# First tile and middle of a hybrid decoder layer: raw weights in the place of their low parts, other PSUM banks, another order

## The chip, the cores and the metric

The kernel runs on the 8 cores of one Trainium2 chip. The metric is the device time of one execution, in microseconds, taken on the slowest core. Each core computes the output of its own 256 tokens of a sequence of 2048, and for that it recomputes the recurrent state from the start of the sequence.

## The reference, cut to what matters

```
u = rmsnorm(x, pre_mix_gain)                      # 2048 tokens x 1024
rg_x, rg_gate, q, k, v, o, i, f = split(u @ w_in) # 6 x 512 columns, and 4 + 4
xc   = causal_conv4(rg_x)
r, i_ = sigmoid(xc @ gate_r), sigmoid(xc @ gate_i)         # 8 diagonal blocks
a    = exp(-8 * r * softplus(-lam))
h_rg = scan(h -> a * h + sqrt(1 - a^2) * (i_ * xc))
y_rg = rmsnorm(h_rg * gelu(rg_gate))
k    = silu(causal_conv4(k));  q likewise
log_f = log_sigmoid(f + b)                        # forget gates of 4 heads
C, n, m = chunkwise matrix state of 4 heads from k, v, i, log_f
y_ml = headRMSNorm(sigmoid(o) * (q C) / max(|q n|, exp(-m)))
x    = x + rmsnorm(concat(y_rg, y_ml) @ w_out)
x    = x + rmsnorm(relu(rmsnorm(x) @ w_up)^2 @ w_down)
```

All of it is float32. A product is made of three passes of TensorE: each operand is split in a high part (rounded to the short format fp32r by ScalarE) and a low part (what is left, by VectorE), and high x high, high x low and low x high are summed.

## The kernel before, in words

The sequence is cut into 8 tiles of 256 tokens (`NT`), the last being the core's own (`OWN`). For each tile TensorE (PE) does six jobs: 0 and 1 (`X_JOB`) project to the channels of the recurrence, 2 and 3 (`K_JOB`) to the keys, 4 and 5 (`V_JOB`) to the values of two chunks of 128 tokens. Between the jobs stand the small products of the same or the tile before: `gate_sums` and `gates_to_tokens` (input and forget gates), `spread_rstd` (the norm's factors), `decay_sums` (sums of the forget gates `lf`), `state_terms` (keys x values), `recurrence_gates(t, g)` (the gates r and i of channel group g), `keys_to_tokens` (transposes), `largest_to_rows` and `spread_stabiliser`. The order of every engine's instructions is written out by hand, each engine works its list strictly in order, and semaphores tie the lists together. So an instruction that waits holds up everything behind it on its engine.

VectorE (DVE) takes the projections out of PSUM (`convolve`, which counts `proj_taken`), does three of four taps of the convolution (`taps`), the forget gates of tile 1 and later (`forget_gates`, 15 short operations, which ends in `lf_made`), `state_update`, the scan (`recurrence`), and all low parts (`low_of(i)` for piece i of the weights, `low_of_xc`, `low_of_x`). ScalarE (ACT) makes the high parts (`high_of_w`), the first tap (`first_tap`), and all functions. GpSimd (POOL) makes the high part of `xc` (`high_of_xc`) and, in tile 0 only, a logarithm for the forget gates (`first_forget_gates`, a chain of 23 short operations), since in tile 0 VectorE has the low parts of the first weights to make.

The first tile is different because its weights only arrive: w_in comes in pieces of 512 KB, 4 each for x, k and v (pieces 0 to 11, `PREFIX_W`). Piece i goes to one of four raw buffers, so piece i + 4 can be loaded only when the low part of piece i is made (`w_split`). `first_features` and `first_tokens` walk a job by pieces, two banks at a time.

The middle is the stretch after the last tile: the core's own queries, gates and outputs, then the product with w_out in its 8 pieces (24 to 31), whose last four are for the mLSTM heads. `head_totals` and `head_outputs` norm the heads, `heads_to_channels` transposes them (PE), `high_of_ml` and `low_of_ml` split them. After the middle comes the MLP.

The lines that set the order on TensorE in and after the first tile are these:

```
                first_features(0, "x")
                gate_sums(0)
                spread_rstd(0)
                gates_to_tokens(0)
                first_features(2, "k")
                decay_sums(0)
```

Of the kernel before, what the change touches and what calls it, by code (L numbers as in the profile page):

```python
# [23 lines left out]
P = 128  # L24
# [9 lines left out]
NG = 4  # L34
# [61 lines left out]
def build(nc, a, out):  # L96
    with ExitStack() as ctx:
# [44 lines left out]
        first_raw = [at(f"first_raw{i}", "X1", [P, D], F32, i * KB4) for i in range(SLOTS)]  # L142
# [106 lines left out]
        bc_ps = st_ps[:, 0:TS]  # L249
        gate_ps = sm[:, 272:304].rearrange("p (c n) -> p c n", c=NCH)  # L250
# [43 lines left out]
        def raw_slot(i):  # L294
            if in_x0(i):
                return g_raw[i - G_FIRST]
            return (first_raw if i < PREFIX_W else late_raw)[turn(i) % SLOTS]

        def raw_of(i):
            t = raw_slot(i)  # L300
            return t[:].rearrange("p (k n) -> p k n", n=512) if i < N_IN else t[:]
# [14 lines left out]
        with nc.Block() as block:  # L316

            @block.sync
            def _(sp):
# [9 lines left out]
                def load_w(i):  # L329
# [5 lines left out]
                    if in_x0(i):  # L335
                        sp.dma_start(raw_slot(i)[:], src).then_inc(sem(f"g_in{i - G_FIRST}"), 16)
                        return
                    if G_FIRST + G_ONLY <= i < G_FIRST + G_ONLY + SLOTS:
                        sp.wait_ge(sem("w_split"), i - SLOTS - G_ONLY + 1)
                    elif i >= SLOTS and i not in range(PREFIX_W, PREFIX_W + SLOTS):  # L340
# [13 lines left out]
                for i in range(PARTS):  # L354
                    ks = slice(i * PART_K, (i + 1) * PART_K)
                    sp.dma_start(raw[:, ks, :], a["xw"][0, :, ks, :]).then_inc(sem(f"first_x_in{i}"), 16)
                    load_w(i)
                sp.dma_start(consts[:], a["consts"]).then_inc(sem("consts_in"), 16)
                sp.dma_start(wif_raw[:], a["wif"]).then_inc(sem("wif_in"), 16)
                load_tokens(0)  # L360
                sp.dma_start(valid[:], a["valid"]).then_inc(sem("valid_in"), 16)
                sp.dma_start(gbias[:], a["gbias"].partition_broadcast(P)).then_inc(sem("valid_in"), 16)
                load_w(4)
                load_w(5)
                sp.dma_start(gate_raw[:], a["gate_w"]).then_inc(sem("gate_w_in"), 16)
                load_w(6)
                load_w(7)
                load_tokens(1)
                load_x(1)
                for i in range(V_FIRST, PREFIX_W):  # L370
                    load_w(i)
                for t in range(2, NT):
# [28 lines left out]
            def _(pool):  # L401
                pool.wait_ge(sem("gate_w_in"), 16)
                nc.gpsimd.tensor_copy(gate_hi[:], gate_raw[:]).then_inc(sem("gate_w_split"), 1)
                pool.wait_ge(sem("gate_w_split"), 1)
                nc.gpsimd.tensor_tensor(gate_lo[:], gate_raw[:], gate_hi[:].bitcast(F32), ALU.subtract).then_inc(sem("gate_w_split"), 1)
# [19 lines left out]

                def first_forget_gates():
                    pool.wait_ge(sem("z_inverse"), 1)
                    cols = slice(0, lam_cols.stop)
                    log1p(*(z[:, cols] for z in (log_z, log_s, log_t, log_o)))
# [10 lines left out]

                pool.wait_ge(sem("valid_in"), 32)
# [8 lines left out]
            def _(pe):  # L450
# [6 lines left out]
                def bank_of(n):  # L457
                    if n >= 3:
# [1582 lines left out]
```

## Time and profile before

| | |
|---|---|
| time, median of 3 runs | 640.91 us (640.42 to 640.94) |
| the profiled execution's own time | 640.28 us |
| its span on the slowest core (core 0) | 638.3 us (the 8 cores: 635.3 to 638.3) |
| PE busy | 606.8 us, 95% |
| DVE busy | 473.7 us, 74% |
| ACT busy | 352.9 us, 55% |
| POOL busy | 20.9 us, 3% |
| share of PE in the chain that ended last | 84% |

An engine's busy time says how long it had an instruction in work. The granted clock is the share of full speed that TensorE was given; 1.00 is 2.4 GHz and 0.50 is 1.2 GHz. All instants below are microseconds from the start of the span of core 0.

### The profile page before, as it was taken

To read this page: it belongs to the slowest core of one execution; us is meant where nothing else is said; L and a number is where in the kernel's file an instruction comes from. 1 tells how busy PE (TensorE), PEld (TensorE's weight loads), DVE (VectorE), ACT (ScalarE), POOL (GpSimd) and SP (SyncE) were. 2 spreads that over 40 slices of the span, in tenths; PEclk is the share of its full clock that TensorE was granted. 3 is DMA by queue.
4 is the path that set the end of the run, shared out by engine and by line. 5 is a ranking of instruction groups with operands and counts; after the bars stand their busy time and mean duration, and the time that the engine had idled before them with its cause. 6 is when DMAs were issued, how large, how long until landed. Compare 5 with 4: busy or idle time off the path is not lost.

```text
span 638.3 us, 10650 instructions; the slowest of 8 cores (635.3 to 638.3 us)
## 1 busy us (share of the span) xinstructions
PE 606.8 (95%) x3903; PEld 542.4 (85%) x3903; DVE 473.7 (74%) x1067; ACT 352.9 (55%) x656; POOL 20.9 (3%) x42
## 2 busy tenths in 40 slices
PE   3697999999999999999999999989899999999996
PEld 3696898998998989989989979868788888888884
DVE  3679788787696796876986989889975666665564
ACT  4587458357465483573662876665455444554432
POOL 0250000000000000000000000000000000000000
PEclk9877999999999999999999999998999999999999
DMA  8970111011110110110016122385465555455511
GB/s 222 335 229 0 68 67 68 1 68 68 67 67 1 68 68 1 67 68 2 1 37 196 67 68 67 111 239 213 145 218 196 188 183 176 185 195 198 194 70 66
DMA packets 18635, 72.54 MB, mean 114 GB/s; under 512 B 2580, under 2 KB 2580, under 8 KB 16536
## 3 DMA queue, kind: packets, MB, share of 16 engines
q1 hardware_dynamic: 18584, 71.87, 33.9%
q8 instruction: 31, 0.51, 0.3%
q14 instruction: 20, 0.16, 0.1%
HBM read 70.81 MB, written 1.05 MB: 113 GB/s over the span
## 4 chain that ended last, share of the span: by engine, by line
PE 84%; DVE 9%; ACT 3%; DMA 2%; issue 2%; SPq 1%; DVEq 0%; ACTq 0%
PE ps L454 60%; PE ps L751 8%; PE ps L752 4%; PE ps L512 2%; PE ps L629 2%; PE ps L562 2%; DMA first_raw<-w_in 2%; PE ps L615 1%; DVE wo_lo L1322 1%; DVE qc L1561 1%; DVE wg_lo L1322 1%; DVE wk_lo L1322 1%; ACT on_junk L1117 0%; PE ps L549 0%; DVE h_t L1506 0%
## 5 line engine op out<-in xcount | busy, mean ns | idle before, releaser
L751 PE MATMUL ps<-v_hl,up_hi 128*128 128x512 f32 x240 | 85.7, 397 | 0.0
L1179 ACT ACTIVATE up_hi<-late_raw 128x1024 fp32r<-128x1024 f32 x32 | 34.0, 1061 | 70.2 <-PE ps L454 69.4
L752 PE MATMUL ps<-v_hl,up_lo 128*128 128x256 f32 x240 | 67.3, 280 | 0.0
L454 PE MATMUL ps<-x_hi,wx_hi 128*128 128x256 f32 x224 | 64.1, 286 | 0.0
L454 PE MATMUL ps<-x_lo,wx_hi 128*128 128x256 f32 x224 | 62.9, 281 | 0.0
L454 PE MATMUL ps<-x_lo,wk_hi 128*128 128x256 f32 x224 | 62.9, 281 | 0.0
L454 PE MATMUL ps<-x_hi,wk_hi 128*128 128x256 f32 x224 | 62.8, 280 | 0.0
L454 PE MATMUL ps<-x_hi,wx_lo 128*128 128x256 f32 x224 | 62.7, 280 | 0.0
L454 PE MATMUL ps<-x_hi,wk_lo 128*128 128x256 f32 x224 | 62.7, 280 | 0.0
L929 ACT ACTIVATE xc<-xbuf,par 128x256 f32<-128x256 f32 x32 | 17.5, 594 | 71.1 <-DVE xbuf L1355 71.1
L1741 DVE TENSOR_TENSOR ff_lo<-ff_sq,ff_hi 128x256 fp32r<-128x256 f32 x32 | 13.6, 425 | 56.3 <-ACT ff_hi L1201 56.1
L751 PEld LDWEIGHTS ps<-v_hl,up_hi 128*128 128x128 f32 x240 | 45.1, 188 | 10.8
L454 PE MATMUL ps<-dn_hi,ff_hi 128*128 128x512 f32 x128 | 51.0, 399 | 1.3 <-DVE ff_lo L1741 1.3
L454 PE MATMUL ps<-wv_hi,x_hi 128*128 128x512 f32 x128 | 52.2, 407 | 0.0
L454 PE MATMUL ps<-wv_lo,x_hi 128*128 128x512 f32 x128 | 51.0, 399 | 0.0
L454 PE MATMUL ps<-wv_hi,x_lo 128*128 128x512 f32 x128 | 50.7, 396 | 0.0
L454 PE MATMUL ps<-dn_hi,ff_lo 128*128 128x512 f32 x128 | 50.3, 393 | 0.0
L454 PE MATMUL ps<-dn_lo,ff_hi 128*128 128x512 f32 x128 | 50.0, 391 | 0.0
L1355 DVE TENSOR_TENSOR xbuf<-ps,rstd_bc 128x512 f32<-128x512 f32 x32 | 22.1, 692 | 37.3 <-issue 34.5
L752 PEld LDWEIGHTS ps<-v_hl,up_lo 128*128 128x128 f32 x240 | 45.3, 189 | 1.1
L454 PEld LDWEIGHTS ps<-x_hi,wx_hi 128*128 128x128 f32 x224 | 42.1, 188 | 0.2
L454 PEld LDWEIGHTS ps<-x_lo,wx_hi 128*128 128x128 f32 x224 | 42.2, 188 | 0.0
(323 smaller groups left out, 1696.0 us busy)
## 6 DMA issues: line engine op xcount, KB each, us to landing
late_raw<-w_up SPq DMA_DIRECT2D x32, 512.0 KB, 3.5
late_raw<-w_down SPq DMA_DIRECT2D x32, 512.0 KB, 4.4
x_tok<-xt SPq DMA_DIRECT2D x8, 1024.0 KB, 6.1
x_raw<-xw SPq DMA_DIRECT2D x7, 1040.0 KB, 5.5
first_raw<-w_in SPq DMA_DIRECT2D x12, 512.0 KB, 8.9
late_raw<-w_in SPq DMA_DIRECT2D x9, 512.0 KB, 3.5
late_raw<-w_out SPq DMA_DIRECT2D x8, 512.0 KB, 4.7
g_raw<-w_in SPq DMA_DIRECT2D x3, 512.0 KB, 13.0
```

The costliest lines, as they stand in the source:

```text
L454: ins = nc.tensor.matmul(out_, w, x, start=(start and z == 0), stop=(stop and z == len(pairs) - 1))
L512: ins = nc.tensor.matmul(at_, w, x, start=(c == 0 and z == 0 and blk % 2 == 0), stop=(c == KT - 1 and z == 2), skip_group_check=True)
L562: ins = nc.tensor.matmul(grow_ps, wif[:, k, :], x[b][:, k, HIST:], start=(k == 0 and z == 0), stop=(k == KT - 1 and z == 1))
L615: ins = nc.tensor.transpose(kt_ps[:, i:i + P], tk[:, p, j, c * P:(c + 1) * P], ident)
L629: ins = nc.tensor.matmul(st_ps[:, j * HE:(j + 1) * HE], ktok[:, p, c, j, :], vk[:, t % 2, c, 2 * p + j, :], start=(c == 0), stop=(c == NCH ...
L751: nc.tensor.matmul(bank, up_hi[f % RING][:, c, :], v_hl[:, c, :], start=(c == 0), stop=False)
L752: ins = nc.tensor.matmul(bank[:, 0:TS], up_lo[f % RING][:, c, :], v_hl[:, c, 0:TS], start=False, stop=(c == KT - 1))
L929: nc.scalar.activation(dst[:, p, j, :], xbuf[:, pair, j, 1:1 + TS], ACT.Identity, scale=col(w, g), bias=col(b, g)).then_inc(sem("tap0_x" i ...
L1179: nc.scalar.activation(up_hi[f % RING][:], raw_slot(i)[:].rearrange("p (k n) -> p k n", n=P), ACT.Copy).then_inc(sem("up_high"), 1)
L1322: ins = nc.vector.scalar_tensor_tensor(out=lo[:, j, :], in0=raw_of(i)[:, j, :], scalar=gain_of(i, j), in1=hi[:, j, :].bitcast(F32), op0=AL ...
L1355: nc.vector.tensor_tensor(xbuf[:, pair, :, HIST:], unit[n % 3].rearrange("p (j n) -> p j n", j=2), rstd_bc[:, t % 2, HIST:].unsqueeze(1).b ...
L1741: nc.vector.tensor_tensor(ff_lo[f % 3][:], ff_sq[f % 2][:], ff_hi[f % 3][:].bitcast(F32), ALU.subtract).then_inc(sem("ff_lo"), 1)
```

## The change

First tile:

- The raw pieces 0 to 11 are loaded into the upper half of the region of their own weight, where the low part will stand (`w_raw`), and the low part is written over them. Their loads no longer wait for low parts, only for the piece four before to have landed. The order of the loads is changed: pieces 4 to 11 and the gates' weights stand ahead of the second tile's x.
- Keys' features go to other banks (`other_bank`: job 3 to the bank of the key transposes; jobs 1 and 2 of tile 1, numbers 7 and 8, to the two banks of `recurrence_gates`). So the keys' features of tile 0 no longer wait for a bank that VectorE must empty, and `recurrence_gates(1, g)` now wait for `proj_taken` 8 and 9.
- TensorE's order: `spread_rstd(0)` and `gates_to_tokens(0)` stand in the middle of the keys' features, `decay_sums(0)` inside the values; jobs 0, 1 and 2 of tile 1 are interleaved with the last small products of tile 0, and `state_terms(0, 0)` stands behind job 2 of tile 1.
- ScalarE makes the high parts of pieces 8 to 11 ahead of the first tap; VectorE's order is new, with the two scans of tile 0 (`recurrence(0, p)`) moved into tile 1; the decay rates move from VectorE to POOL and the low part of the gates' weights from POOL to VectorE.

Middle: on VectorE `head_totals` and `head_outputs` stand ahead of `low_of(29)` and the last three pieces alternate with `low_of_ml`; on ScalarE `head_roots` stands ahead of `high_of_w(29)`; `gained_residual(1)` stands ahead of `gain_mix(0, 1)`.

```
-        first_raw = [at(f"first_raw{i}", "X1", [P, D], F32, i * KB4) for i in range(SLOTS)]
+        w_raw = {u: at(f"w{u}_raw", place, [P, KT, 512], F32, 16384) for u, place in zip("xvk", "ABC")}
...
+        other_bank = {3: kt_ps, JOBS + 1: ri_ps[0], JOBS + 2: ri_ps[1]}
...
+                    if i < PREFIX_W:
+                        if i >= SLOTS:
+
+                            sp.wait_ge(sem(f"w_in{i % SLOTS}"), 16 * (i // SLOTS))
+                        sp.dma_start(raw_of(i).rearrange("p k n -> p (k n)"), src).then_inc(sem(f"w_in{i % SLOTS}"), 16)
+                        return
...
                 def bank_of(n):
-                    if n >= 3:
-
-                        pe.wait_ge(sem("proj_taken"), n - 2)
-                    return unit[n % 3]
+                    if n in (JOBS + 1, JOBS + 2):
+                        pe.wait_ge(sem("ri_taken"), n - JOBS + 2)
+                    elif n > 3:
+
+                        pe.wait_ge(sem("proj_taken"), 1 if n == JOBS else n - 2)
+                    return bank_at(n)
...
+                        if n and c == KT // 2:
+                            spread_rstd(0)
+                            gates_to_tokens(0)
...
+                    if t == 1:
+                        pe.wait_ge(sem("proj_taken"), JOBS + 2 + g % 2)
...
                 first_features(0, "x")
                 gate_sums(0)
-                spread_rstd(0)
-                gates_to_tokens(0)
                 first_features(2, "k")
-                decay_sums(0)
-                recurrence_gates(0, 0)
-                recurrence_gates(0, 1)
+                for g in range(NG):
+                    recurrence_gates(0, g)
+                first_tokens(4)
+                job(1, 0)
                 largest_to_rows(0)
-                recurrence_gates(0, 2)
-                recurrence_gates(0, 3)
-                first_tokens(4)
+                job(1, 1)
                 spread_stabiliser(0)
                 keys_to_tokens(0, 0)
                 spread_rstd(1)
                 gate_sums(1)
                 keys_to_tokens(0, 1)
+                gates_to_tokens(1)
+                job(1, 2)
                 for t in range(1, NT):
                     own = t == OWN
-                    job(t, 0)
-                    state_terms(t - 1, 0)
-                    gates_to_tokens(t)
-                    job(t, 1)
-                    job(t, 2)
+                    if t > 1:
+                        job(t, 0)
+                        state_terms(t - 1, 0)
+                        gates_to_tokens(t)
+                        job(t, 1)
+                        job(t, 2)
+                    else:
+                        state_terms(0, 0)
                     decay_sums(t)
...
+                for t in range(1, NT):
                     own = t == OWN
                     convolve(t, 0)
                     gate_values(t)
-                    if t:
-                        state_update(t - 1, 0)
+                    if t == 1:
+                        recurrence(0, 0)
+                    state_update(t - 1, 0)
                     taps(t, 0)
                     convolve(t, 1)
...
+                    forget_gates(t)
                     low_of_xc(t, 0)
                     taps(t, 1)
+                    if t == 1:
+                        recurrence(0, 1)
                     convolve(t, 2)
...
                 low_of(28)
-                low_of(29)
                 head_totals()
                 head_outputs()
+                low_of(29)
+                low_of_ml(0)
                 low_of(30)
+                low_of_ml(1)
                 low_of(31)
-                for h in range(NG):
-                    low_of_ml(h)
+                low_of_ml(2)
+                low_of_ml(3)
```

The change moves instructions, so three places of the engines' lists are shown. In them x_hi_82 and x_lo_84 are tile 1's x, wk the keys' weights, a `[waits ...]` names the semaphores that an instruction waits for, and L454 of before is L476 of after (the same product). TensorE before, where job 2 of tile 1 ends: the decay sums (L576, wait for `lf_made`) follow directly.

```order
L454 MATMUL ps<-x_lo_84,wk_hi 128x256
L454 MATMUL ps<-x_hi_82,wk_lo 128x256
L576 MATMUL ps<-lf,consts 128x8 [waits lf_made]
L578 MATMUL ps<-lf,consts 128x4
L581 MATMUL ps<-consts,lf 4x1 x2
L629 MATMUL ps<-vk,ktok 128x129 [waits rstd_copied,vk_n_made,state_made,proj_taken,ktok_made]
L629 MATMUL ps<-vk,ktok 128x129 x3
L454 MATMUL ps<-xc_hi,gate_hi 128x256 [waits xc_split,ri_taken]
```

The same place of after: the first `state_terms` (L662, first pair) now stands between job 2 and the decay sums (L605).

```order
L476 MATMUL ps<-x_lo_84,wk_hi 128x256
L476 MATMUL ps<-x_hi_82,wk_lo 128x256
L662 MATMUL ps<-vk,ktok 128x129 [waits vk_n_made,rstd_copied,proj_taken,ktok_made]
L662 MATMUL ps<-vk,ktok 128x129 x3
L605 MATMUL ps<-lf,consts 128x8 [waits lf_made]
L607 MATMUL ps<-lf,consts 128x4
L610 MATMUL ps<-consts,lf 4x1 x2
L662 MATMUL ps<-vk,ktok 128x129 [waits rstd_copied,vk_n_made,state_made,proj_taken,ktok_made]
L662 MATMUL ps<-vk,ktok 128x129 x3
L476 MATMUL ps<-xc_hi,gate_hi 128x256 [waits proj_taken,xc_split,ri_taken]
```

What moved: before, jobs 1 and 2 of tile 1 (96 products) stood between the first `state_terms` and the decay sums; now nothing does, and the gates' products have one more wait, for `proj_taken`.

VectorE in tile 1, after, from the state update to the second part of `recurrence`: `state_update(0, 0)` (L1508, waits for `st_mm` of that first `state_terms`), the taps (L1404), `convolve(1, 1)` (L1387), and the forget gates from L1337 on, whose middle rows are left out.

```order
L1508 SCALAR_TENSOR_TENSOR state<-state,s_old,ps 128x129 [waits s_old_made,st_mm,dve_step]
...
L1404 SCALAR_TENSOR_TENSOR xc<-xbuf,par,xc 128x256 [waits dve_step] x4
L1383 COPY xbuf<-xbuf 128x2x4
L1387 TENSOR_TENSOR xbuf<-ps,rstd_bc 128x2x256 [waits rstd_copied,proj_done,front_made]
L1337 TENSOR_SCALAR log_t<-log_z 128x8 [waits fz_made]
...
L1445 TENSOR_SCALAR lf<-lf,valid 128x8 [waits dve_step]
L1416 TENSOR_TENSOR xc_lo<-xc,xc_hi 128x512 [waits xc_high]
...
L1532 SCALAR_TENSOR_TENSOR bv<-bv,valid,ti 128x512 [waits ix_made,sb_made]
L1536 SCALAR_TENSOR_TENSOR h_t<-av,carry,bv 128x256 [waits dve_step]
L1536 SCALAR_TENSOR_TENSOR h_t<-av,carry,bv 128x256
L1539 COPY carry<-h_t 128x2 [waits h_made]
```

Before, the list was the same from the state update to the low part of `xc` and held no scan here; the scans (L1532 to L1539) stood in tile 0.

ScalarE around the first tap of tile 0, before: the norm's factors (L913), the first tap (L929), and only then more weights.

```order
L949 ACTIVATE gate_rows<-ps 16x256 [waits gate_mm]
L913 ACTIVATE rstd_bc<-ps 128x256 [waits bc_mm]
L929 ACTIVATE xc<-xbuf,par 128x256 [waits front_made,proj_taken]
L929 ACTIVATE xc<-xbuf,par 128x256
L955 ACT_TABLE_LOAD
L955 ACTIVATE log_z<-fa 128x8 [waits fa_made]
```

ScalarE after, at the same place (L946 the norm's factors, L928 the high parts, L962 the first tap):

```order
L946 ACTIVATE rstd_bc<-ps 128x256 [waits bc_mm]
L928 ACTIVATE wv_hi<-wv_raw,par 128x512 [waits w_in0]
...
L928 ACTIVATE wv_hi<-wv_raw,par 128x512 [waits w_in3]
L928 ACTIVATE wv_hi<-wv_raw,par 128x512
L962 ACTIVATE xc<-xbuf,par 128x256 [waits front_made,proj_taken]
L962 ACTIVATE xc<-xbuf,par 128x256
```

Eight high parts of the values' weights have moved in between the norm's factors and the first tap.

## Rows read from the trace of the kernel before

**Rows 1.** Stretches: length, busy (count) of PE, PEld, DVE, ACT, POOL, clock, DMA.

```profile
25.40:32.60 7.20, 1.20 (x8) 0.72 (x6) 6.68 (x10) 2.94 (x6) 3.77 (x2) 0.71 0.98 334
68.60:91.40 22.80, 22.17 (x186) 21.49 (x186) 16.82 (x54) 9.62 (x17) 0.61 (x1) 1.00 0.19 68
91.40:116.00 24.60, 24.60 (x167) 21.80 (x166) 20.75 (x53) 16.79 (x35) 0.61 (x1) 1.00 0.13 44
116.00:366.00 250.00, 250.00 (x1873) 234.08 (x1872) 194.38 (x542) 137.41 (x271) 7.37 (x12) 1.00 0.16 54
```

**Rows 2.** PE in tile 0: start, length, line, operands, idle before and releaser.

```profile
32.67 0.58 PE L512 MATMUL ps<-x_hi,wk_hi 128*128 128x256 f32 x1 [4.24 <-DVE xbuf L1355]
...
52.28 0.58 PE L454 MATMUL ps<-xc_hi,gate_hi 128*128 128x256 f32 x1 [3.13 <-ACT ti L975]
...
55.88 0.63 PE L454 MATMUL ps<-wv_hi,x_hi 128*128 128x512 f32 x1
```

**Rows 3.** The stretch after PE's wait in tile 0, columns as in rows 1.

```profile
32.67:38.59 5.92, 5.92 (x27) 5.92 (x28) 5.68 (x19) 5.89 (x10) 1.67 (x3) 0.50 0.59 221
```

**Rows 4.** ScalarE, high parts of pieces 8 to 11.

```profile
40.69 5.00 ACT L895 ACTIVATE wv_hi<-first_raw,par 128x512 fp32r<-128x512 f32 x8
```

**Rows 5.** The page's data rate in 40 slices of 15.96 us.

```profile
GB/s 222 335 229 0 68 67 68 1 68 68 67 67 1 68 68 1 67 68 2 1 37 196 67 68 67 111 239 213 145 218 196 188 183 176 185 195 198 194 70 66
```

**Rows 6.** VectorE in tile 0: keys' weights' low parts twice, the taps between.

```profile
26.62 5.18 DVE L1322 SCALAR_TENSOR_TENSOR wk_lo<-first_raw,par,wk_hi 128x512 fp32r<-128x512 f32 x4 [0.35 <-ACT wk_hi L895]
...
33.75 2.47 DVE L1372 SCALAR_TENSOR_TENSOR xc<-xbuf,par,xc 128x256 f32<-128x256 f32 x6
...
37.28 2.67 DVE L1322 SCALAR_TENSOR_TENSOR wk_lo<-first_raw,par,wk_hi 128x512 fp32r<-128x512 f32 x4
```

**Rows 7.** POOL: gates' low part, first and last step of the forget gates' chain.

```profile
27.26 2.66 POOL L405 TENSOR_TENSOR gate_lo<-gate_raw,gate_hi 128x1024 fp32r<-128x1024 f32 x1
...
37.45 0.58 POOL L417 TENSOR_TENSOR log_s<-log_z,log_t 128x12 f32<-128x12 f32 x1 [0.48 <-DVE log_t L1421]
...
46.19 0.61 POOL L439 CAST xc_hi<-xc 128x512 fp32r<-128x512 f32 x1
```

**Rows 8.** PE in tile 1: decay sums, first and last product of a gate group.

```profile
91.38 0.28 PE L576 MATMUL ps<-lf,consts 128*128 128x8 f32 x2
...
92.90 0.36 PE L454 MATMUL ps<-xc_hi,gate_hi 128*128 128x256 f32 x1
...
93.58 0.28 PE L454 MATMUL ps<-xc_hi,gate_lo 128*128 128x256 f32 x1
```

**Rows 9.** VectorE: two scans' starts, state update, forget gates, next low part.

```profile
72.96 0.74 DVE L1502 SCALAR_TENSOR_TENSOR bv<-bv,valid,ti 128x512 f32<-128x512 f32 x1
...
75.37 0.75 DVE L1502 SCALAR_TENSOR_TENSOR bv<-bv,valid,ti 128x512 f32<-128x512 f32 x1
...
81.22 0.73 DVE L1478 SCALAR_TENSOR_TENSOR state<-state,s_old,ps 128x129 f32<-128x129 f32 x2
...
85.95 0.69 DVE L1355 TENSOR_TENSOR xbuf<-ps,rstd_bc 128x512 f32<-128x512 f32 x1 [1.54 <-issue]
86.56 0.16 DVE L1305 TENSOR_SCALAR log_t<-log_z 128x8 f32<-128x8 f32 x1
...
89.55 0.68 DVE L1384 TENSOR_TENSOR xc_lo<-xc,xc_hi 128x512 fp32r<-128x512 f32 x1
```

**Rows 10.** Middle, ScalarE: high part of piece 29.

```profile
426.01 1.04 ACT L890 ACTIVATE wout_hi<-late_raw 128x1024 fp32r<-128x1024 f32 x1
```

**Rows 11.** Middle, VectorE: low part of piece 29, two takings of the mix.

```profile
427.08 1.22 DVE L1319 TENSOR_TENSOR wout_lo<-late_raw,wout_hi 128x1024 fp32r<-128x1024 f32 x1 [1.82 <-ACT wout_hi L890]
...
439.57 0.75 DVE L1673 SCALAR_TENSOR_TENSOR h<-ps,rho,both_gains 128x512 f32<-128x512 f32 x1 [0.36 <-ACT junk L1141]
...
442.30 0.75 DVE L1673 SCALAR_TENSOR_TENSOR h<-ps,rho,both_gains 128x512 f32<-128x512 f32 x1 [0.55 <-ACT junk L1141]
```

**Rows 12.** Middle, PE: the transposes of the heads.

```profile
430.65 1.51 PE L699 MATMUL ps<-consts,on 128*128 128x128 f32 x8 [2.23 <-DVE on L1644]
```

More of the change, by code:

```diff
@@ L401, in _ @@
             def _(pool):
[L402 to L405, printed above, removed]
                 steps = 0
@@ L995, in _ @@
                 nc.scalar.activation(wif[:, :, 0:8], wif_g[:], ACT.Copy).then_inc(sem("wif_split"), 1)
+                high_of_w(4)
                 square_tokens(0)
-                nc.scalar.activation(table_junk[:], eps_col[:], ACT.Sqrt)
                 root_of_x(0)
-                for i in range(4, 6):
+                high_of_w(5)
+                high_of_w(6)
+                copy_gates(0)
+                high_of_w(7)
+                copy_rstd(0)
+                for i in range(V_FIRST, PREFIX_W):
                     high_of_w(i)
-                copy_gates(0)
-                copy_rstd(0)
                 for t in range(NT):
@@ L1007, in _ @@
                     gate_exp(t)
-                    if t == 0:
-                        for i in range(6, V_FIRST):
-                            high_of_w(i)
-                    if not own:
+                    if t and not own:
                         square_tokens(t + 1)
                     first_tap(t, 1)
-                    if t == 0:
-                        for i in range(V_FIRST, PREFIX_W):
-                            high_of_w(i)
-                    elif not own:
+                    if t and not own:
                         high_of_x(t + 1)
@@ L1253, in _ @@
                 head_squares(1)
-                high_of_w(N_IN + 5)
                 head_roots()
-                for i in range(N_IN + 6, N_SMALL):
+                for i in range(N_IN + 5, N_SMALL):
                     high_of_w(i)
@@ L1793, in _ @@
                 nc.vector.tensor_tensor(wif[:, :, 8:16], wif_g[:], wif[:, :, 0:8].bitcast(F32), ALU.subtract).then_inc(sem("wif_split"), 1)
+                low_of(4)
+                low_of(5)
                 dve.wait_ge(sem("consts_in"), 16)
                 inverse_rms(0)
-                low_of(4)
-                low_of(5)
+                low_of(6)
+                low_of(7)
+                convolve(0, 0)
                 dve.wait_ge(sem("valid_in"), 32)
-                for t in range(NT):
+                gate_values(0)
+                taps(0, 0)
+                convolve(0, 1)
+                inverse_of_z(gate_cols, "fz_made")
+                dve.wait_ge(sem("gate_w_split"), 1)
+                nc.vector.tensor_tensor(gate_lo[:], gate_raw[:], gate_hi[:].bitcast(F32), ALU.subtract).then_inc(sem("gate_w_split"), 1)
+                low_of_xc(0, 0)
+                taps(0, 1)
+                convolve(0, 2)
+                low_of(8)
+                low_of_xc(0, 1)
+                low_of(9)
+                low_of(10)
+                low_of(11)
+                low_of_x(1)
+                convolve(0, 3)
+                taps(0, 2)
+                token_weights(0)
+                taps(0, 3)
+                stabiliser(0)
+                gated_input(0, 0)
+                k_silu(0, 0)
+                gated_input(0, 1)
+                k_silu(0, 1)
+                inverse_rms(1)
+                key_weights(0)
+                weighted_values(0, 0)
+                weighted_values(0, 1)
+                for t in range(1, NT):
                     own = t == OWN
@@ L1830, in _ @@
                         low_of(12)
-                    if t == 0:
-                        low_of(10)
-                        low_of(11)
-                    elif not own:
+                    else:
                         low_of_x(t + 1)
```

105 lines of the change are left out of this document (52 added, 53 removed).

## The prediction

> **What bounds the kernel now.** I read the busy time by stretches first, to find where TensorE (PE) has slack. From 68.6 us on it has next to none: 24.60 us busy of 24.60 in the rest of tile 1, 250.00 of 250.00 in tiles 2 to 7 [rows 1]. Whatever makes tile 2 start later or earlier shifts the end by as much. Then I read PE's rows one by one where it is not full. In tile 0 it works from 10 us on and waits three times: it has 1.20 us of work in the 7.20 us from 25.40 [rows 1], since the keys' features wait 4.24 us for VectorE to empty a bank [rows 2], and 3.13 us at the third group of gates for ScalarE [rows 2]. Each wait costs more than itself: for 5.92 us after the first the granted clock is 0.50, that is 1.2 GHz [rows 3]. The third place is the middle, where PE waits 2.23 us for the normed heads [rows 12].
>
> **The change, part by part.** I walk the new lists with the old durations.
>
> 1. Keys' features start at once. Their two banks are free, their first piece is loaded earlier, and the norm's factors come later. They start at 25.4 instead of 32.67 [rows 2], +7.3 us in hand, at full clock. Twelve products take about 1.4 us (six from 92.90 to the start of the last at 93.58, 0.68 plus one spacing [rows 8]); the 96 take 11.3 us and the two small ones inside about 1, so PE is done with them at 37.7.
>
> 2. What PE meets then is the gates of tile 0, and the way to them has become longer. The norm's factors are spread in the middle of the keys, at 25.4 + 5.6 = 31.0, which takes some 1.1 us with ScalarE's copy (an estimate: PE does this and the gates' transposes in the 1.20 us of its busy time from 25.40 [rows 1]): 32.1. ScalarE then makes the eight high parts of pieces 8 to 11, 5.00 us [rows 4]: 37.1. Are the pieces there? Up to the last of them 9.33 MB are asked for (12 pieces of 512 KB, x 1.04 MB, and the small tensors). The first two slices of the page moved 222 and 335 GB/s x 15.96 us = 8.89 MB by 31.9 us, so the last lands near 34 [rows 5], before ScalarE wants it. Only now come the first tap, 0.6 us to its first half, VectorE's taps, 2.5 us [rows 6], the second `convolve`, 0.8, and the inverse, 0.4: the forget gates' chain on POOL starts at 41.4 against 37.45. From there to the high part of `xc` took 8.74 us, and 0.6 for that part itself [rows 7]; with 0.7 for its low part the third group of gates starts at 51.8, against 52.28 [rows 2]. PE has waited some 5 us before the first group (43.2) and 6 before the third. The fourth follows at once, since ScalarE has taken the first two by then, and the values start at 51.8 + 2 x 1.3 (at 1.2 GHz) = 54.4 against 55.88 [rows 2]. Of 7.3 us in hand 1.5 are left. Bounds: 4 if POOL's chain needs 6 us beside an idle VectorE, -1 if the last piece lands 2 us late.
>
> 3. From the values to job 2 of tile 1. The products are the same; the decay sums lie inside the values (0.6), the gates' transposes wait about 0.4 for ScalarE, and the clock comes back after as much work as before. Before, PE was at the decay sums of tile 1 at 91.38 [rows 8]; now it is there, all other work done, at 90.4: 1 us ahead.
>
> 4. The new stall, on which the forecast rests. The first `state_terms` now stands right in front of the decay sums. VectorE waits in `state_update(0, 0)` for it, and behind that stand the taps, `convolve(1, 1)` and the forget gates, whose result `lf` the decay sums want. Their length: 0.7 (81.22, to the taps) + 2.4 (taps, [rows 6]) + 0.8 (the copy ahead and 85.95 to 86.56) + 3.0 (86.56 to 89.55) = 6.9 us [rows 9]. Before, two jobs of 5.7 us covered it. No earlier end of tile 0 helps, since the chain starts at PE's own product. So the decay sums start at 90.4 + 6.9 + 0.1 = 97.4, 6.0 us later than before. Queued behind them on PE are the second `state_terms`, all gates of tile 1 and job 3.
>
> 5. A second one right behind. The second group of gates now needs the bank of job 2, which `convolve(1, 2)` empties. Ahead of that on VectorE stand 0.6 (low part), 2.4 (taps), 2.4 (the moved scan: 75.37 less 72.96 [rows 9]) and 0.8: 6.2 us after 97.4, so 103.6. PE has 2 to 4 us of work meanwhile. Before, that group started at about 93.6 (last product of the first at 93.58 [rows 8]): 10.0 us late.
>
> 6. The clock. After such waits it was at 1.2 GHz for 5.92 us [rows 3]; six more us of work at half speed cost 3.0. Bounds 1.5 and 4.5. Tile 1 ends 13.0 us late. VectorE's queue behind `convolve(1, 2)` is as it was in relation to PE, so nothing more is lost, and nothing is given back in 250 full us [rows 1].
>
> 7. Everything else in tile 0 I cost at nothing: the memsets, biases and the inverse for the decay rates run before the first x lands, the table load of the square root runs while ScalarE waits for it, the removed waits of SyncE only move loads earlier, and the low part of the gates' weights (1.2 us on VectorE, by the row of that size [rows 11]) is in the sum of 2 only as work ahead of the first group at 43.2. If that cover were gone, each would cost its own 0.2 to 1.3 us.
>
> 8. Middle. ScalarE's 1.04 us [rows 10] and VectorE's 1.22 [rows 11] of piece 29 leave the way to the transposes, which can start 2.1 us earlier, by nearly all of the 2.23 us that PE waits [rows 12]. Piece 29 is next and its successors alternate with the heads' low parts, each ready before PE's three products of 0.7 us reach it. But VectorE's work after the heads' low parts (both gains, 3.7 us) starts as before; what it gives is its two idle spells of 0.36 and 0.55 us [rows 11] and the swap of `gained_residual(1)` with a piece of 0.6. I take 1.6; bounds 0 and 3.4 (the wait, and a clock that stays up).
>
> A rule that speaks against this change: POOL and VectorE work at once in two new places. In the trace four low parts take 5.18 us [rows 6] while POOL's 2.66 us subtraction runs beside them [rows 7], and the next four 2.67 us without it [rows 6]: 2.5 us lost. The Trainium skill (SBUF — State Buffer, section "SBUF: two separate sides") says that these two engines share one pair of ports, an exclusive lock that one instruction holds to its end; the trace agrees. By that, the decay rates' chain on POOL at 5 to 13 us, beside VectorE's first low parts, could push PE's first product from 10.1 by one or two of POOL's short steps, 0.3 to 0.6 us, and the moved subtraction takes one such block away.
>
> **Sum.** +13.0 in tile 1 (which holds the 1 us of gain before it) and -1.6 in the middle: +11.4. The profiled execution took 640.28 us for a span of 638.3; the new one gives 651.7, and beside the median of 640.91, 652.3. I say 652.0.
>
> **Rivals.**
> - Slower by 9 to 14 us, as above: 0.66. Speaks for it: the two waits follow from the order alone.
> - Tile 0 gives back more: POOL's chain is short (6 us instead of 8.7, VectorE being idle half of it) and the clock recovers early. Then the values start 2.7 us earlier and the clock costs 1.5 less: +7, 647.5 us. In the rows the chain's first step takes 0.58 us beside a busy VectorE. Against it: VectorE has five pieces of work in that window. Chance 0.13.
> - More is lost: the last piece lands late, the clock falls in the keys too or stays low through all of tile 1's small products, POOL's lock holds the start. 2 + 2 us: 656. Chance 0.12.
> - The other side: faster. It needs PE not to wait at the decay sums of tile 1, one mechanism: VectorE must be through with the forget gates when job 2 ends. It decides at 6.9 us of chain against the 0 us of cover. With the cover whole, items 4 to 6 fall away and 1 + 1.6 us of gain would stand: 638.3 us. The order of the lists speaks against it. Chance 0.06.
> - The change does nothing in sum: tile 0 saves about 10 us, as its waits and slow stretches together hold, and the stalls take them. 641. PE would have to run from 37.7 into the gates without a wait, while ScalarE's list has 5.00 us of high parts before the first tap. Chance 0.03.
>
> **How the numbers follow.** The time is that of the first case. Its own range is 649.5 to 655. Eight times in ten needs parts of the neighbours on both sides: 647 to 656.5. A change of 0.2%, 1.3 us, is about what a measurement of this kernel can tell from none. Faster 0.06, same 0.03, slower 0.91.
>
> **What would show it.** PE's keys' features start near 25.5 with no wait (item 1). The first taps of `xc` start near 37.7 (2). The values start near 54.4 (2). The wait of the first decay product of tile 1, releaser VectorE's `lf`, is near 7 us (4). The second group of gates waits 3 us for `xbuf` (5). The granted clock is 0.50 for some us after it (6). Tile 2 starts near 129 instead of 116. The wait ahead of the heads' transposes is below 0.3 us (8). The forecast is wrong if PE's wait in front of the decay sums is short, or if tile 0 ends more than 4 us earlier than 1 us ahead.

## The result, and the profile after

The changed kernel takes 650.05 us (median of 4 runs, 649.46 to 650.6) against 640.92 us before (4 runs): ratio 1.0141 [1.0127, 1.0155], 9.1 us slower. In the profiled executions the slowest core went from 638.3 to 648.3 us, +10.0. Some executions are several per cent longer, with a lower clock on one die; every figure here is from the others.

Stretches of core 2, the slowest, cut as in [rows 1]: length, busy (count) of PE, PEld, DVE, ACT, POOL, clock, DMA.

```profile
25.40:37.70 12.30, 12.30 (x105) 11.97 (x104) 7.25 (x17) 8.20 (x15) 1.25 (x1) 1.00 1.00 325
37.70:54.40 16.70, 6.12 (x31) 5.68 (x31) 12.73 (x27) 11.07 (x21) 8.01 (x22) 0.78 0.12 47
...
91.40:116.00 24.60, 16.73 (x101) 15.89 (x102) 21.71 (x62) 11.52 (x22) 1.68 (x2) 0.79 0.18 65
...
128.00:378.00 250.00, 250.00 (x1871) 233.87 (x1869) 194.24 (x542) 137.48 (x272) 7.39 (x12) 1.00 0.17 54
```

PE is now full in the keys' features, where it had 1.20 us of work in 7.20, and from 128 us on it is as full as before. In between it has 10.6 us without work behind the keys and 7.9 us in the tile 1 stretch that was full in [rows 1] (1.2 us of the wait for `lf` lie ahead of it). The waits say for whom (us in all, times, longest):

```profile
PE ps L476 <- DVE xc_lo L1416: 10.6, 2, 5.3
PE ps L605 <- DVE lf L1445: 7.1, 1, 7.1
PE ps L476 <- DVE xbuf L1387: 2.0, 1, 2.0
```

PE's rows at those places (start, length, operands, idle before and releaser), with the first product of the kernel and of the keys' features:

```profile
10.49 0.58 PE L539 MATMUL ps<-x_hi,wx_hi 128*128 128x256 f32 x1 [10.49 <-DVE wx_lo L1354]
...
26.35 0.29 PE L539 MATMUL ps<-x_hi,wk_hi 128*128 128x256 f32 x1
...
43.99 0.55 PE L476 MATMUL ps<-xc_hi,gate_hi 128*128 128x256 f32 x1 [5.26 <-DVE xc_lo L1416]
...
52.21 0.55 PE L476 MATMUL ps<-xc_hi,gate_hi 128*128 128x256 f32 x1 [5.32 <-DVE xc_lo L1416]
...
89.78 0.39 PE L662 MATMUL ps<-vk,ktok 128*128 128x129 f32 x2
97.25 0.60 PE L605 MATMUL ps<-lf,consts 128*128 128x8 f32 x2 [7.08 <-DVE lf L1445]
...
103.76 0.36 PE L476 MATMUL ps<-xc_hi,gate_hi 128*128 128x256 f32 x1 [2.02 <-DVE xbuf L1387]
```

The keys' features start with no wait (32.67 behind 4.24 us before, [rows 2]); the third group of gates starts at 52.21, where it started at 52.28. So the 6.3 us of earlier start were gone by then. The two last rows are the new stalls. What VectorE did in them:

```profile
90.27 0.73 DVE L1508 SCALAR_TENSOR_TENSOR state<-state,s_old,ps 128x129 f32<-128x129 f32 x2 [1.55 <-PE ps L662]
90.92 2.46 DVE L1404 SCALAR_TENSOR_TENSOR xc<-xbuf,par,xc 128x256 f32<-128x256 f32 x6
...
93.50 0.69 DVE L1387 TENSOR_TENSOR xbuf<-ps,rstd_bc 128x512 f32<-128x512 f32 x1
94.10 0.16 DVE L1337 TENSOR_SCALAR log_t<-log_z 128x8 f32<-128x8 f32 x1
...
96.96 0.23 DVE L1445 TENSOR_SCALAR lf<-lf,valid 128x8 f32<-128x8 f32 x1
97.10 0.69 DVE L1416 TENSOR_TENSOR xc_lo<-xc,xc_hi 128x512 fp32r<-128x512 f32 x1
97.70 2.46 DVE L1404 SCALAR_TENSOR_TENSOR xc<-xbuf,par,xc 128x256 f32<-128x256 f32 x6
100.08 0.74 DVE L1532 SCALAR_TENSOR_TENSOR bv<-bv,valid,ti 128x512 f32<-128x512 f32 x1
100.86 1.62 DVE L1536 TENSOR_TENSOR_SCAN h_t<-av,carry,bv 128x256 f32<-128x256 f32 x2
...
102.92 0.69 DVE L1387 TENSOR_TENSOR xbuf<-ps,rstd_bc 128x512 f32<-128x512 f32 x1
```

VectorE waits for PE's `state_terms` (1.55 us, the bracket of the first row) and then has no idle spell up to 103.6, while PE idles: the two take turns. The chain that ended last (start, length, what) gives the price. After, then before:

```profile
111.99 6.97 PE ps L476 x36
...
128.16 5.66 PE ps L476 x48
```

```profile
116.49 5.66 PE ps L454 x48
```

The x48 is the first job of tile 2: 11.67 us late. The middle gives 1.7 back. Its eight transposes now follow the products ahead of them directly (compare [rows 12]), and a wait of 1.5 us for the gained residual (`h1g`) has appeared behind, ahead of the MLP:

```profile
440.14 1.09 PE L732 MATMUL ps<-consts,on 128*128 128x128 f32 x8
```

```profile
PE ps L757 <- DVE h1g L1706: 1.5, 1, 1.5
```

11.67 less 1.7 is the 10.0 of the spans.

### The profile page after: what moved, and what is told of

It reads as the page before. It is cut to its first block, busy times and chain, and to the rows that moved or that the text cites. A ratio compares the mean times of both kernels' runs of the same rounds, so it can differ in the third digit from the quotient of the medians.

```text
span 648.3 us, 10668 instructions; the slowest of 8 cores (646.0 to 648.3 us)
## 1 busy us (share of the span) xinstructions
PE 607.3 (94%) x3903; PEld 543.0 (84%) x3903; DVE 472.9 (73%) x1066; ACT 353.8 (55%) x656; POOL 24.1 (4%) x62
## 4 chain that ended last, share of the span: by engine, by line
PE 79%; DVE 10%; issue 1%; ACT 1%; DVEq 0%; POOL 0%
PE ps L476 59%; PE ps L784 8%; PE ps L785 4%; PE ps L662 2%; PE ps L591 2%; PE ps L648 1%; DVE wo_lo L1354 1%; DVE qc L1581 1%; DVE h_t L1536 1%; DVE xc L1404 1%; DVE wg_lo L1354 1%; DVE wout_lo L1351 0%; PE ps L772 0%; DVE dn_lo L1740 0%; PE ps L578 0%
## 5 line engine op out<-in xcount | busy, mean ns | idle before, releaser
L476 PE MATMUL ps<-x_hi,wx_hi 128*128 128x256 f32 x224 | 64.0, 286 | 0.0
L476 PE MATMUL ps<-x_hi,wk_hi 128*128 128x256 f32 x224 | 63.7, 284 | 0.0
L476 PE MATMUL ps<-x_lo,wk_hi 128*128 128x256 f32 x224 | 63.6, 284 | 0.0
L476 PE MATMUL ps<-x_hi,wk_lo 128*128 128x256 f32 x224 | 63.3, 283 | 0.0
L476 PE MATMUL ps<-x_lo,wx_hi 128*128 128x256 f32 x224 | 62.9, 281 | 0.0
L476 PE MATMUL ps<-x_hi,wx_lo 128*128 128x256 f32 x224 | 62.7, 280 | 0.0
L962 ACT ACTIVATE xc<-xbuf,par 128x256 f32<-128x256 f32 x32 | 17.5, 594 | 65.7 <-DVE xbuf L1387 65.7
L476 PE MATMUL ps<-dn_hi,ff_hi 128*128 128x512 f32 x128 | 51.0, 399 | 1.3 <-DVE ff_lo L1761 1.3
L476 PE MATMUL ps<-wv_hi,x_hi 128*128 128x512 f32 x128 | 52.1, 407 | 0.0
L476 PE MATMUL ps<-wv_lo,x_hi 128*128 128x512 f32 x128 | 50.9, 398 | 0.0
L476 PE MATMUL ps<-wv_hi,x_lo 128*128 128x512 f32 x128 | 50.5, 394 | 0.0
L476 PE MATMUL ps<-dn_hi,ff_lo 128*128 128x512 f32 x128 | 50.3, 393 | 0.0
L476 PE MATMUL ps<-dn_lo,ff_hi 128*128 128x512 f32 x128 | 50.0, 391 | 0.0
L1387 DVE TENSOR_TENSOR xbuf<-ps,rstd_bc 128x512 f32<-128x512 f32 x32 | 22.2, 692 | 36.3 <-issue 31.6
L962 ACT ACTIVATE kc<-xbuf,par 128x256 f32<-128x256 f32 x32 | 17.5, 595 | 52.1 <-DVE xbuf L1387 52.1
L476 PEld LDWEIGHTS ps<-x_lo,wk_hi 128*128 128x128 f32 x224 | 43.0, 192 | 0.0
```

The source lines that it names most:

```text
L476: ins = nc.tensor.matmul(out_, w, x, start=(start and z == 0), stop=(stop and z == len(pairs) - 1))
L962: nc.scalar.activation(dst[:, p, j, :], xbuf[:, pair, j, 1:1 + TS], ACT.Identity, scale=col(w, g), bias=col(b, g)).then_inc(sem("tap0_x" i ...
L1387: nc.vector.tensor_tensor(xbuf[:, pair, :, HIST:], bank_at(n).rearrange("p (j n) -> p j n", j=2), rstd_bc[:, t % 2, HIST:].unsqueeze(1).br ...
```

## The experiments

They were timed in three groups, each against the kernel before in the same runs. "Under the changed kernel" compares medians of two groups; by the ratios to before the differences come out 0.1 to 0.7 us smaller. Rows are those of each run's slowest core, and line numbers shift by a few from kernel to kernel.

**The middle alone** (the kernel before, with the changed order in the middle).

```diff
                 low_of(28)
-                low_of(29)
                 head_totals()
                 head_outputs()
+                low_of(29)
+                low_of_ml(0)
...
-                gain_mix(0, 1)
                 gained_residual(1)
+                gain_mix(0, 1)
```

> The kernel before with the middle part of the change alone. Theory: the middle is worth 1.6 to 1.7 us by itself (the step into the MLP came 1.7 us closer to the end of tile 1 in the trace of after), so 639.2 us against 640.9, and PE's 2.23 us wait ahead of the heads' transposes falls under 0.3 us. Rival: what PE gains at the transposes is given back in front of the MLP, 640.9 us.

The high part of piece 29 on ScalarE also stands behind the roots, as in the whole change.

Measured: 639.01 us, ratio 0.9971 [0.996, 0.9983], 1.7 us faster than the 640.7 of before in the same runs. The 2.2 us wait of before ahead of the transposes is gone, and the new wait for `h1g` is there:

```profile
PE ps L724 <- DVE h1g L1685: 1.5, 1, 1.5
```

**The first tile alone** (the changed kernel, with the middle of before, all three of its edits undone).

```diff
-                head_totals()
-                head_outputs()
                 low_of(29)
+                head_totals()
+                head_outputs()
```

> The changed kernel with the middle of the kernel before, so the first tile's part of the change alone. Theory (the two parts are far apart and PE is full between them, so they add): 1.7 us above the changed kernel, about 651.7 us. Rival (the middle's gain depends on when tile 7 ends): 650.0 or 653 us.

Measured: 651.90 us, ratio 1.0171 [1.0157, 1.0185], 11.0 us above the 640.87 of before. Less 1.7 that makes 9.3; the whole change gave 9.1. The two parts add.

**The way to the gates of tile 0.** ScalarE makes one of the four high parts, then the first tap, and the others behind the taps.

```diff
                 copy_rstd(0)
-                for i in range(V_FIRST, PREFIX_W):
-                    high_of_w(i)
+                high_of_w(V_FIRST)
                 for t in range(NT):
                     first_tap(t, 0)
                     gate_exp(t)
+                    if t == 0:
+                        high_of_w(V_FIRST + 1)
...
                     first_tap(t, 1)
+                    if t == 0:
+                        high_of_w(V_FIRST + 2)
+                        high_of_w(V_FIRST + 3)
```

> The kernel after, with ScalarE's first tap of tile 0 moved ahead of three of the four high parts of the values' pieces. Theory: the 5.00 us of high parts are what holds the gates of tile 0, through the forget gates' chain on POOL; the first tap comes 3.6 us earlier, the values start near 50.8 instead of 54.3, and the whole shift reaches the end: 646.5 us against 650.1. Rival: PE's waits in tile 0 hang on the loads or on something else, so no more than 1 us: 649 to 650.1.

Measured: 646.03 us, ratio 1.0084 [1.0065, 1.0102], 4.0 us under the changed kernel. The waits in tile 0 fell from 10.6 to 8.3 us, those in tile 1 are the same to a tenth:

```profile
PE ps L476 <- DVE xc_lo L1420: 8.3, 2, 6.6
PE ps L605 <- DVE lf L1449: 7.1, 1, 7.1
PE ps L476 <- DVE xbuf L1391: 2.0, 1, 2.0
```

The third group of gates starts at 48.24 instead of 52.21, 4.0 us earlier. Of that 2.3 are the waits, 1.25 are the first two groups, which now run at full clock (1.65 us for 2.90), and 0.4 is PE being through with the keys earlier. So an earlier end of tile 0 goes straight to the end of the kernel and shortens neither stall, as a chain that starts at PE's own product must.

**Forget gates first.** VectorE makes the forget gates of tile 1 ahead of the state update and the scans.

```diff
                     if t == 1:
-                        recurrence(0, 0)
-                    state_update(t - 1, 0)
+                    if t > 1:
+                        state_update(t - 1, 0)
                     taps(t, 0)
                     convolve(t, 1)
                     forget_gates(t)
+                    if t == 1:
+                        state_update(0, 0)
+                        recurrence(0, 0)
...
                     convolve(t, 2)
+                    token_weights(t)
+                    if t == 1:
+                        recurrence(0, 1)
```

> The kernel after, with VectorE's list of tile 1 alone changed: the forget gates ahead of the state update of tile 0, and the two scans of tile 0 behind them and behind the third convolution. Theory: the two waits of TensorE in tile 1 are the loss; the decay sums come 4.6 us earlier (wait 2.5 us instead of 7.1), the second group of gates 4.3 us earlier, time 645.7 us, down to 644 if the clock stays up. Rival: the loss of after sits in tile 0 (loads, banks, order there) and the waits in tile 1 only absorb it; then the time stays near 650.

Measured: 646.48 us, ratio 1.0092 [1.0079, 1.0106], 3.6 us under the changed kernel, 0.8 less than expected.

```profile
92.31 0.39 PE L605 MATMUL ps<-lf,consts 128*128 128x8 f32 x2 [2.49 <-DVE lf L1445]
...
99.30 0.55 PE L476 MATMUL ps<-xc_hi,gate_hi 128*128 128x256 f32 x1 [1.61 <-DVE xbuf L1387]
```

The long wait fell from 7.08 to 2.49 us, and the second group of gates starts 4.46 us earlier (99.30 for 103.76). But its first product takes 0.55 us, as at 1.2 GHz, where it took 0.36, and the chain's row of 36 products behind it starts only 3.61 us earlier (108.38 for 111.99). The granted clock in 96 to 110 us is 0.69; it took 0.85 us.

**Useless products in the waits.** 48 products ahead of the decay sums and 20 ahead of the second group of gates, into a free bank. Nothing of the computation changes.

```diff
                         state_terms(0, 0)
+                        filler(48)
                     decay_sums(t)
...
                     recurrence_gates(t, 0)
+                    if t == 1:
+                        filler(20)
                     recurrence_gates(t, 1)
```

> The kernel after with 48 products of no use put in TensorE's first wait of tile 1 (5.6 us of 7.1) and 20 in its second (2.3 us); the result is the same, their output is overwritten. Theory: the clock that falls in these waits costs 1.6 us (products from 105.0 to 108.4 us ran at 1.2 GHz); with the array kept busy it does not fall: 648.5 us. Rival 1: the forecast's size for it, 3.0 us: 647. Rival 2: the wait ends by VectorE alone and the clock costs nothing: 650.1. If the fillers come to stand in the way, it gets slower.

Measured: 648.43 us, ratio 1.0126 [1.011, 1.0143], 1.6 us under the changed kernel (1.0 by the ratios, whose intervals overlap, so the trace has to settle it). The granted clock in 104 to 109 us, here and in the changed kernel:

```profile
104.00:109.00 5.00, 5.00 (x45) 5.00 (x44) 5.00 (x9) 4.50 (x11) 0.00 (x0) 1.00 0.01 3
```

```profile
97.20:101.76 4.56, 4.49 (x22) 4.15 (x22) 4.53 (x10) 0.00 (x0) 1.07 (x1) 0.52 0.01 2
104.00:109.00 5.00, 5.00 (x31) 5.00 (x31) 4.96 (x11) 4.93 (x12) 0.00 (x0) 0.66 0.00 0
```

```profile
103.27 0.36 PE L476 MATMUL ps<-xc_hi,gate_hi 128*128 128x256 f32 x1
...
109.94 6.97 PE ps L476 x36
```

From the second group to the chain's row of 36 products it takes 6.67 us here and 8.23 in the changed kernel (103.76 to 111.99): the clock behind the stalls costs 1.56 us. From the decay sums to that row it takes 13.2 us on all eight cores here, and 14.7 to 15.2 on those of the changed kernel, so it is 1.5 to 1.9 us by the core. The 0.52 in 97.20 to 101.76 costs nothing, since PE waits for VectorE behind it anyway: from the decay sums to the second group it is 6.51 us in the changed kernel and 6.52 here. The useless products did not keep the clock up everywhere: 1.44 us of the first wait were left, and behind them, in 97 to 104 us, it is 0.76.

**One bank.** Job 2 of tile 1 has its old bank again.

```diff
-        other_bank = {3: kt_ps, JOBS + 1: ri_ps[0], JOBS + 2: ri_ps[1]}
+        other_bank = {3: kt_ps, JOBS + 1: ri_ps[0]}
...
-                        pe.wait_ge(sem("proj_taken"), JOBS + 2 + g % 2)
+                        pe.wait_ge(sem("proj_taken"), JOBS + 2)
```

> The changed kernel in which job 2 of tile 1 has its old bank again, so that the second group of gates waits only for job 1 to be taken. Theory (the second wait is a cost of its own): its 2.0 us vanish and the wait of 7.1 us stays; with the clock as it is 648.0 us. If half of the low clock behind it goes as well, 647.3. Rival (the second wait hides another one, for ScalarE or VectorE, in the groups behind): 649.5 to 650 us.

Measured: 648.62 us, ratio 1.0122 [1.0109, 1.0136], 1.4 us under the changed kernel (the intervals just overlap). The wait for `xbuf` is gone, but the old bank has a wait of its own, for the values of tile 0 that VectorE takes out of it:

```profile
84.75 0.38 PE L476 MATMUL ps<-x_hi,wk_hi 128*128 128x256 f32 x1 [1.01 <-DVE vk L1495]
...
98.64 0.60 PE L605 MATMUL ps<-lf,consts 128*128 128x8 f32 x2 [7.07 <-DVE lf L1445]
```

So the third bank was worth 1.0 us at one end and cost 2.0 and some clock at the other.

**The order of tile 1 near before.** Tile 0 stays as changed; job 2 of tile 1 again stands between the first `state_terms` and the decay sums, and two of the edits above (forget gates first, one bank) are in.

```diff
                 first_tokens(4)
+                largest_to_rows(0)
                 job(1, 0)
-                largest_to_rows(0)
-                job(1, 1)
                 spread_stabiliser(0)
...
                 gates_to_tokens(1)
+                job(1, 1)
+                state_terms(0, 0)
                 job(1, 2)
```

> The changed kernel with tile 0 as it is, but tile 1 again in an order near the kernel before: the first state terms stand behind job 1 and ahead of job 2 of tile 1, job 2 has a bank of its own again, and VectorE makes the forget gates ahead of the state update and of the two scans. Theory (the two waits and the low clock behind them are the whole loss of tile 1): both waits of 7.1 and 2.0 us vanish, PE comes to the gates of tile 1 about 1.2 us ahead of the kernel before, and the middle gives its 1.7 us: about 638 us, that is 12 us under the changed kernel. Rival (the order of tile 1 only moved a wait that VectorE's work would cause anyway): a wait of 3 to 7 us comes back at the stabiliser, the gates' transposes or the decay sums, 641 to 645 us.

Measured: 642.72 us, ratio 1.0028 [1.0018, 1.0039], 7.3 us under the changed kernel and 1.9 above the kernel before. The theory promised 638. Both stalls are gone and another has come:

```profile
PE ps L648 <- DVE tk L1420: 3.1, 1, 3.1
```

PE waits for the keys of tile 1 (`tk`) at their transposes, ahead of tile 2. It came to the decay sums at 90.25, 1.1 us ahead of before, yet job 0 of tile 2 starts at 121.29, 4.8 us late. The granted clock in 91.40 to 116.00 is 0.86 instead of 1.00 in [rows 1]. The rival said that a wait would come back and gave 641 to 645 us, but named three other places.

The same execution shows what the clock alone costs there. All eight cores have this wait of 3.1 us. Core 1, the slowest, has a clock of 0.86 in that stretch, core 7 keeps 1.00. Core 1, then core 7:

```profile
109.56 1.11 PE L648 MATMUL ps<-consts,tk 128*128 128x128 f32 x4 [3.08 <-DVE tk L1420]
...
121.29 5.66 PE ps L476 x48
```

```profile
108.05 0.66 PE L648 MATMUL ps<-consts,tk 128*128 128x128 f32 x4 [3.07 <-DVE tk L1420]
...
117.00 5.66 PE ps L476 x48
```

From the transposes to tile 2 it is 11.73 us on core 1 and 8.95 on core 7: 2.8 us for the clock. So such a wait does not lower the clock on every core. The kernel pays for it all the same, since its time is that of the slowest core.

**This order, and the first tap early.**

> The kernel of the tile 1 order with, beside that, ScalarE's first tap ahead of three of the four high parts of the values' weights. Theory (the length of the way to the gates of tile 0 is a cost of its own, 4.0 us as measured with the taps alone): about 634 us, the fastest of all. Rival (the 4.0 us came partly out of the stalls of tile 1, and with these gone VectorE or ScalarE is late in tile 1): 636 to 638 us.

Measured: 639.19 us, ratio 0.9976 [0.9967, 0.9986], 1.7 us under before and 3.5 under the last kernel. The theory's 634 was missed: it counted 4.0 us off the 638 that the last kernel had not reached. PE is at the decay sums at 87.14, the wait at the key transposes stays:

```profile
106.43 1.12 PE L648 MATMUL ps<-consts,tk 128*128 128x128 f32 x4 [3.05 <-DVE tk L1424]
```

VectorE's list in tile 1 up to its keys is the one of before plus the two scans of tile 0, 2.4 us each. If that sets the pace, less work for VectorE there shortens the wait. The next two kernels try it.

**One scan back into tile 0,** into the spell in which VectorE waits for ScalarE's key weights.

```diff
+                    if t == 0:
+                        recurrence(0, 0)
                     dve.wait_ge(sem("kw_made"), t + 1)
...
                         state_update(0, 0)
-                        recurrence(0, 0)
```

> The fastest kernel of the tile part so far (tile 1 order and first tap early) with the first of the two scans of tile 0 put back into tile 0, into the 2.4 us in which VectorE waits there for ScalarE's key weights. Theory (in tile 1 VectorE is the late engine, and the 4.8 us of scans moved into it are why PE waits 3.1 us for the keys of tile 1): the 3.1 us wait ahead of the key transposes falls to about 0.7, and tile 2 starts 2.4 us earlier: 636.5 us, or 635.5 if the clock behind the wait gains too. Rival (the wait is for ScalarE's function table or for the transposed keys' buffer and not for the length of VectorE's list): 639 us, unchanged.

Measured: 634.04 us, ratio 0.9904 [0.9887, 0.992]: 5.2 us less than the last kernel (4.6 by the ratios), where 2.7 was expected.

```profile
103.07 0.66 PE L648 MATMUL ps<-consts,tk 128*128 128x128 f32 x4 [0.60 <-DVE tk L1424]
```

```profile
91.40:116.00 24.60, 24.00 (x159) 21.18 (x158) 20.81 (x48) 14.51 (x30) 0.00 (x0) 1.00 0.13 44
```

The wait fell by 2.45 us, as it should. The rest is the clock: 1.00 in this stretch on all eight cores, where the kernel with the 3.05 us wait had 0.86. From the transposes to tile 2 it is 8.95 us here (103.07 to 112.02) and was 11.76 (106.43 to 118.19): 2.8 us, which had been put at 1 at most. The two traces differ by more than the medians, 6.2 us at tile 2, because the profiled execution of the last kernel lay 0.9 us above its median.

**Tile 2's low part of x behind the keys as well.**

```diff
-                    else:
+                    elif t > 1:
                         low_of_x(t + 1)
                     convolve(t, 3)
...
+                        if t == 1:
+                            low_of_x(2)
                         inverse_rms(t + 1)
```

> The kernel with the scan in the gap and, beside that, VectorE's 2.3 us low part of tile 2's x put behind the keys of tile 1. Theory: the wait ahead of the key transposes is gone and the clock stays at 1.00 from tile 1 on; from the gates of tile 1 to job 0 of tile 2 it takes the 23.6 us of the kernel before, so about 633.5 us, 7.4 us under the kernel before and the fastest of all. Rival (VectorE is only late at another place, the norm's factors or the key weights of tile 1): 635 to 636 us with a wait of 1 to 2 us in tile 1 or at the start of tile 2.

Measured: 633.04 us, ratio 0.9887 [0.9872, 0.9901], the fastest of all, 7.2 us under the kernel before and 16 to 17 under the changed one. In tile 1 PE has no wait left (8.3 us of waits stay in tile 0), and its stretch is as full as in [rows 1]:

```profile
91.40:116.00 24.60, 24.60 (x164) 21.84 (x163) 20.55 (x48) 14.36 (x30) 0.00 (x0) 1.00 0.12 44
```

```profile
111.16 5.66 PE ps L476 x48
```

Tile 2 starts 5.33 us before its old instant of 116.49. With 1.7 of the middle that is 7.0 of the 7.2 us.

## Why the prediction was right

It said 652.0 (647 to 656.5); 650.05 was measured. The steps, by their numbers:

1. PE is through with the keys' features at 38.7 instead of 37.7. They start at 26.35 and not 25.4, of which 0.4 us is the first product of all (10.49 for 10.11). The rest is the low clock of the start, which lasted for 27 products and not 21.
2. Waits of 5.26 and 5.32 us (some 5 and 6 said), third group at 52.21 (51.8 said, though the terms given for it add up to 51.4), values at 54.91 (54.4). POOL's chain (20 steps in the trace, not 23) starts at 42.24 and its last work, the high part of `xc`, at 50.66: 8.42 us, near the 8.74 of before and not the 6 of a rival. With three of ScalarE's four high parts behind the first tap, 4.0 us came back.
3. PE free at 90.17 (97.25 less 7.08); 90.4 was said.
4. The wait is 7.08 us (6.9 + 0.1 said). With the state update taken out of the way to the forget gates it fell to 2.49, and with job 2 of tile 1 back as cover it was gone.
5. Second group at 103.76 (103.6 said), its wait 2.02 us and not 3, because PE's work between the waits, partly at low clock, is 4.5 us.
6. **The term that was mis-sized.** The clock was priced at 3.0 us, as six us of work at half speed. The filler puts it at 1.56, at the lower bound of 1.5. The 97.20 to 101.76 stretch at 0.52 is not on the path, and behind the second wait the first products ran fast (0.36 us) before the clock fell. That is so on four of the eight cores; on the others the first product took 0.55, and the clock cost up to 1.9. So tile 1 ended 11.67 us late and not 13.0.
7. Nothing else was lost: 250.00 us of 250.00 from 128 on.
8. 1.7 us in the middle (1.6 said), shown by the middle alone and by the tile alone.

The sum was +11.4, the spans gave +10.0: 1.3 of the difference is tile 1, by item 6. The medians gave +9.1. Most of that last gap is the choice of execution: the profiled one of the kernel before took 640.28 us, 0.6 under its median.

Two things the prediction did not see, and the stalls hid the first. Its faster rival, "the cover whole", was priced at 638.3; with the cover whole the kernel took 642.72. The price took VectorE's list for unchanged, while two scans of tile 0 now stand in tile 1, and they ask for a wait of 3.1 us and its clock as soon as the stalls no longer give VectorE time to catch up.

The second is the start. The rule cited against the change, from the Trainium skill (SBUF — State Buffer, section "SBUF: two separate sides"), is an exclusive lock between VectorE and POOL. It fits the forget gates' chain of tile 0. Its first step takes 1.06 us and ends as VectorE's subtraction beside it ends (43.30 and 43.24), and a step of the same kind takes 0.20 later:

```profile
42.07 1.17 DVE L1827 TENSOR_TENSOR gate_lo<-gate_raw,gate_hi 128x1024 fp32r<-128x1024 f32 x1
```

```profile
42.24 1.06 POOL L427 TENSOR_TENSOR log_s<-log_z,log_t 128x8 f32<-128x8 f32 x1 [0.46 <-DVE log_t L1451]
...
49.15 0.20 POOL L433 TENSOR_TENSOR log_o<-log_o,log_s 128x8 f32<-128x8 f32 x1
...
50.66 0.61 POOL L458 CAST xc_hi<-xc 128x512 fp32r<-128x512 f32 x1
```

But it is not why PE's first product comes 0.38 us late, though that lies within the 0.3 to 0.6 that was worked out from it. ScalarE's first high part and VectorE's first low parts after, then before:

```profile
7.66 1.33 ACT L928 ACTIVATE wx_hi<-wx_raw,par 128x512 fp32r<-128x512 f32 x2 [2.54 <-DMA wx_raw<-w_in]
9.02 1.42 DVE L1354 SCALAR_TENSOR_TENSOR wx_lo<-wx_raw,par,wx_hi 128x512 fp32r<-128x512 f32 x2 [3.16 <-ACT wx_hi L928]
```

```profile
7.27 1.33 ACT L895 ACTIVATE wx_hi<-first_raw,par 128x512 fp32r<-128x512 f32 x2 [1.93 <-DMA first_raw<-w_in]
8.64 1.41 DVE L1322 SCALAR_TENSOR_TENSOR wx_lo<-first_raw,par,wx_hi 128x512 fp32r<-128x512 f32 x2 [2.56 <-ACT wx_hi L895]
```

VectorE's low parts take the same time beside POOL's chain as without it. They start 0.38 us later, since the first piece of w_in landed that much later on this core. On core 0 of the same execution they start at 8.29, earlier than before. The agreement in size was luck.

## What to carry to other kernels

When a small product that starts another engine's chain is moved in front of the product that needs the chain's end, the whole chain becomes a wait, and no gain upstream shortens it. After an order is mended, look again at the engine that was being waited for: work that was moved onto it costs nothing while the stall lasts and shows as the next stall after (3.1 us here). Price a wait of TensorE with its clock: with 2.45 us of the last wait gone, the kernel was some 5 us faster.

## What the runs showed of the hardware

- The low clock does not always begin at the wait's end. Behind waits of 5.26 and 7.08 us the first product is slow (0.55 and 0.60 us); behind the 2.02 us wait at 103.76 it takes 0.36, and the clock falls later. Of the eight cores of that execution four show 0.36 there and four 0.55.
- A wait of 0.60 us left the clock at 1.00 for the whole stretch on all eight cores, a wait of 3.05 us at the same place brought it to 0.86. It need not: in one execution with a wait of 3.1 us on every core, one kept 1.00, one had 0.93 and six 0.86, and between 1.00 and 0.86 lay 2.8 us.
- Useless products in the waits kept the clock at 1.00 in 104 to 109 us, where it was 0.66, and the work behind them took 1.56 us less. Ahead of that, in 97 to 104 us, it was 0.76 in spite of them.
- A third bank for a product has two ends: it took a wait of 1.01 us away where it was filled and made one of 2.02 where it was wanted back.
